# Dealing 16 experts to 11 instead of 13 row blocks of a mixture-of-experts stage, with trios cut into 32-column pieces

### What does this kernel compute?

```python
x = h.reshape(B * T, D)                          # D = 1024; 512 rows and 8 rows
gp = softmax(x @ w_rg);  g_idx = argmax(gp);  g_w = max(gp)         # one of 4 groups
el = take(( x @ w_re).reshape(-1, 4, 4), g_idx)                     # its 4 experts
tv, ti = top_k(el, 2);  tw = softmax(tv) * g_w                      # two of them
gates = sum(one_hot(g_idx * 4 + ti, 16) * tw)                       # 16 gates a row, two not zero
act = silu(x @ w_gate[e]) * (x @ w_up[e]) * gates[e]                # 1024 x 512 each, for 16 e
y = sum_e act @ w_down[e]                                           # 512 x 1024
```

### What does the change do?

The 16 experts fill 11 units. The letters of `KINDS` are one for each unit: S holds one expert in 128 rows, P two in 64 rows each, and A and B together three: one in 96 rows of A, one in 96 rows of B, and a shared one in the last 32 rows of each. A trio's matmuls are cut into pieces of 32 columns, so four for each step of 128 rows. By rank the first three experts have 128 rows, the next six 96, the last seven 64. `slot_plan` deals each load the buffer whose last use comes earliest. The second add of a unit takes its rows behind the first expert's, and all row adds skip indices past the last token, where padding rows were added to spare rows of `x_rows` before. The lists, keys and spill counts follow the new places. The diff, cut to its core:

```diff
@@ -54,10 +54,11 @@
 RSQRT_SEED = 0x5F3759DF
 SLOTS = 6
 SLOTS_MOE = 9
-SINGLES = 10
-UNITS = SINGLES + (EXPERTS - SINGLES) // 2
-HALF = P // 2
-PAIRED = (2, 6, 11)
+KINDS = "SSPABABABPS"
+UNITS = len(KINDS)
+SINGLES = KINDS.count("S")
+WIDE = KINDS.count("A") + KINDS.count("B")
+HALF, QUARTER = P // 2, P // 4
 FIXED = 2
 ABSENT = 1025.0
 LISTS = UNITS + FIXED
...
@@ -71,44 +72,91 @@
 BIG = 3.0e38
 
 
+def segments():
+
+    one, wide, small, q, shared, out, ranks = 0, SINGLES, SINGLES + WIDE, 0, None, [], {}
+    for kind in KINDS:
+        if kind == "S":
+            out.append([(q, slice(0, P), 0)])
+            ranks[q], one, q = one, one + 1, q + 1
+        elif kind == "P":
+            out.append([(q, slice(0, HALF), HALF), (q + 1, slice(HALF, P), HALF)])
+            ranks[q], ranks[q + 1], small, q = small, small + 1, small + 2, q + 2
+        elif kind == "A":
+            shared = q + 1
+            out.append([(q, slice(0, P - QUARTER), QUARTER), (shared, slice(P - QUARTER, P), HALF)])
+            ranks[q], ranks[shared], wide, small, q = wide, small, wide + 1, small + 1, q + 2
+        else:
+            out.append([(q, slice(0, P - QUARTER), QUARTER), (shared, slice(P - QUARTER, P), P - QUARTER)])
+            ranks[q], wide, q = wide, wide + 1, q + 1
+    return out, [ranks[q] for q in range(EXPERTS)]
+
+
+SEGMENTS, RANK_AT = segments()
+ADDS = sum(len(parts) for parts in SEGMENTS)
+
+
 def places_of(u):
 
-    q = u + sum(1 for pair in PAIRED if pair < u)
-    return [q, q + 1] if u in PAIRED else [q]
-
-
-def ranks_in_sequence():
-
-    one, two, out = 0, SINGLES, []
+    return [q for q, rows, first in SEGMENTS[u]]
+
+
+def last_unit_of(q):
+
+    return max(u for u in range(UNITS) if q in places_of(u))
+
+
+def pieces_of(u):
+
+    out = []
+    for q, rows, first in SEGMENTS[u]:
+        step = QUARTER if KINDS[u] in "AB" else rows.stop - rows.start
+        cuts = [slice(at, at + step) for at in range(rows.start, rows.stop, step)]
+        out += [(q, cut, cut is cuts[-1] and u == last_unit_of(q)) for cut in cuts]
+    return out
+
+
+def loads_in_order():
+
+    out = []
     for u in range(UNITS):
-        if u in PAIRED:
-            out += [two, two + 1]
-            two += 2
-        else:
-            out.append(one)
-            one += 1
+        new = [q for q in places_of(u) if not any(q in places_of(v) for v in range(u))]
+        out += [(q, j) for js in ((0, 1), (2,)) for q in new for j in js]
     return out
 
 
-def loads_in_order():
-
-    return [(q, j) for u in range(UNITS) for js in ((0, 1), (2,)) for q in places_of(u) for j in js]
+def slot_plan():
+
+    steps = [(0, 0), (0, 1)]
+    for u in range(UNITS):
+        steps += [(u + 1, 0), (u + 1, 1)] * (u + 1 < UNITS) + [(u, 2)]
+    last_use = [-1] * SLOTS_MOE
+    count = [1] * SLOTS + [0] * (SLOTS_MOE - SLOTS)
+    slot, load = {}, {}
+    for q, j in loads_in_order():
+        s = last_use.index(min(last_use))
+        slot[q, j], load[q, j] = s, count[s]
+        count[s] += 1
+        last_use[s] = steps.index((last_unit_of(q), j))
+    return slot, load, count, last_use
+
+
+SLOT, LOAD, LOADS, LAST_USE = slot_plan()
 
 
 def slot_of(q, j):
 
-    return loads_in_order().index((q, j)) % SLOTS_MOE
+    return SLOT[q, j]
 
 
 def load_of(q, j):
 
-    n = loads_in_order().index((q, j))
-    return n // SLOTS_MOE + (1 if n % SLOTS_MOE < SLOTS else 0)
+    return LOAD[q, j]
 
 
 def loads_of(s):
 
-    return sum(1 for q, j in loads_in_order() if slot_of(q, j) == s) + (1 if s < SLOTS else 0)
+    return LOADS[s]
 
 
 def const_layout():
...
@@ -628,7 +671,7 @@
                     unit(weights[j][bass.ds(l * EXPERTS + expert[q], 1)], s, load_of(q, j), l)
 
                 if l + 1 < DEPTH:
-                    for s in (3, 4, 5):
+                    for s in sorted((3, 4, 5), key=lambda s: LAST_USE[s]):
                         layer_weights(s, l + 1)
                     sp.wait_ge(ht_ps, l * UNITS + UNITS)
                     sp.sem_inc(tick, 1)
...
@@ -1016,9 +1059,8 @@
 
                     pe.wait_ge(hot_ok, l * LISTS + FIXED + u + 1)
                     for t in range(TILES):
-                        for rows in halves_of(u):
-                            mm = pe.matmul(bank[0][rows, u * PAY:(u + 1) * PAY], hot[:, u % 2, t, rows], pay[:, t, :],
-                                           start=(t == 0), stop=(t == TILES - 1))
+                        mm = pe.matmul(bank[0][:, u * PAY:(u + 1) * PAY], hot[:, u % 2, t, :], pay[:, t, :],
+                                       start=(t == 0), stop=(t == TILES - 1))
                     mm.then_inc(idx_ps, 1)
 
                 def gathered(u):
...
@@ -1045,11 +1087,11 @@
                         for q in places_of(u):
                             landed(q, j)
                     for k in ks:
-                        for q, rows in zip(places_of(u), halves_of(u)):
+                        for q, rows, frees in pieces_of(u):
                             s = slot_of(q, j)
                             mm = pe.matmul(bank[2 + 2 * b + j][rows, :], xe_t[:, b, k, rows],
                                            slots[s][:, k * F:(k + 1) * F], start=(k == 0), stop=(k == KC - 1))
-                            if k == KC - 1:
+                            if k == KC - 1 and frees:
                                 mm.then_inc(slot_used[s], 1)
                     if ks[-1] == KC - 1:
                         pe.matmul(bank[7][0:1, 0:1], ones[:, 0:1], ones[:, 0:1], start=True, stop=True)\
...
@@ -1072,12 +1114,12 @@
                     pe.wait_ge(y_ok, l * 2 * UNITS + u * 2 + 1)
                     for k in ks:
                         for j in range(2):
-                            for q, rows in zip(places_of(u), halves_of(u)):
+                            for q, rows, frees in pieces_of(u):
                                 s = slot_of(q, 2)
                                 mm = pe.matmul(bank[j][rows, :], hid_t[:, b, k, rows],
                                                slots[s][:, k * D + j * F:k * D + (j + 1) * F],
                                                start=(k == 0), stop=(k == FC - 1))
-                                if k == FC - 1 and j == 1:
+                                if k == FC - 1 and j == 1 and frees:
                                     mm.then_inc(slot_used[s], 1)
                     if ks[-1] == FC - 1:
                         pe.matmul(bank[2 + 2 * b][0:1, 0:1], ones[:, 0:1], ones[:, 0:1], start=True, stop=True)\
...
@@ -1464,13 +1506,14 @@
                 def add_rows(e):
                     b = e % 2
                     pool.wait_ge(y_ok, l * 2 * UNITS + 2 * e + 3)
-                    for i, rows in enumerate(halves_of(e)):
+                    for i, (q, rows, first) in enumerate(SEGMENTS[e]):
                         pool.wait_ge(y_add, adds_before(l, e) + 16 * i)
                         pool.sem_inc(tick, 1)
                         n, at = (P, UNITS + 1 + e) if i else (rows.stop, e)
                         pool.indirect_dma_start(out=x_rows[:, :],
                                                 out_offset=bass.IndirectOffsetOnAxis(ap=rows_g[0:n, at:at + 1], axis=0),
-                                                in_=ye[0:n, b, :], in_offset=None, compute_op=ALU.add)\
+                                                in_=ye[0:n, b, :], in_offset=None, bounds_check=TOK - 1,
+                                                oob_is_err=False, compute_op=ALU.add)\
                             .then_inc(y_add, 16)
 
                 gather(0)
...
@@ -1975,12 +2019,15 @@
                 v.tensor_reduce(ranks[:, 1, :], rival, AX, ALU.add)
                 v.drain()
                 tt(place, across(1), cs("rank_at").unsqueeze(2).to_broadcast([P, EXPERTS, EXPERTS]), ALU.is_equal)
-                v.tensor_scalar(ranks[:, 2, :], ranks[:, 1, :], SINGLES - 0.5, float(HALF), ALU.is_gt, ALU.mult)
+                v.tensor_scalar(ranks[:, 2, :], ranks[:, 1, :], SINGLES - 0.5, None, ALU.is_gt)
                 tt(t16[4], t16[1], ranks[:, 1, :].unsqueeze(1).to_broadcast([P, TILES, EXPERTS]), ALU.mult)
                 v.drain()
                 tt(rival, place, iota_e.unsqueeze(1).to_broadcast([P, EXPERTS, EXPERTS]), ALU.mult)
-                tt(key[:, :, :], key[:, :, :], ranks[:, 2, :].unsqueeze(1).to_broadcast([P, TILES, EXPERTS]), ALU.add)
-                v.drain()
+                v.scalar_tensor_tensor(ranks[:, 2, :], ranks[:, 1, :], SINGLES + WIDE - 0.5, ranks[:, 2, :],
+                                       ALU.is_gt, ALU.add)
+                v.drain()
+                v.scalar_tensor_tensor(key[:, :, :], ranks[:, 2, :].unsqueeze(1).to_broadcast([P, TILES, EXPERTS]),
+                                       float(QUARTER), key[:, :, :], ALU.mult, ALU.add)
                 v.tensor_reduce(ranks[:, 3, :], rival, AX, ALU.add)
                 v.tensor_reduce(few[:, 14, :], t16[4], AX, ALU.add)
                 v.drain()
...
@@ -1990,8 +2037,6 @@
```

(44 more changed lines are left out.)

### Where does the old version spend its time?

The page is one execution under the profiler, slowest core; times in us unless marked ns, Lnnn a source line. Parts: engine busy times, 40 slices in busy tenths (PEclk is TensorE's granted clock), DMA queues, the critical chain, the costliest instruction groups (busy, mean ns, idle before and its releaser), DMA issues.

```text
span 1447.7 us, 15259 instructions
## 1 busy us (share of the span) xinstructions
PE 1282.0 (89%) x4590; PEld 609.0 (42%) x4590; DVE 573.0 (40%) x1162; ACT 267.5 (18%) x1106; POOL 202.0 (14%) x159
## 2 busy tenths in 40 slices
PE   4989997899499999999568999978994999999993
PEld 3434454445244444444233444544542444444441
DVE  4569965632651110111047699665326411110100
ACT  2004553321100000000010136524101000000000
POOL 0005650000000111100100065500000011101101
PEclk9989997899689999999869899969995999999997
DMA  9602450592375999999880035406924479999973
GB/s 295 230 1 86 144 183 12 155 356 101 145 271 199 361 384 372 391 384 314 274 257 0 1 111 164 149 11 174 384 99 179 182 250 375 384 382 378 385 248 96
DMA packets 104464, 321.05 MB, mean 222 GB/s; under 512 B 10824, under 2 KB 11394, under 8 KB 104316
## 3 DMA queue, kind: packets, MB, share of 16 engines
q1 hardware_dynamic: 90880, 281.10, 52.4%
q0 software_dynamic: 8000, 24.26, 7.3%
q10 hardware_dynamic: 5500, 14.67, 2.7%
HBM read 296.94 MB, written 31.78 MB: 227 GB/s over the span
## 4 chain that ended last, share of the span: by engine, by line
PE 70%; DVE 17%; DMA 4%; issue 3%; DVEq 3%; SPq 1%; ACT 0%; POOLq 0%; POOL 0%; ACTq 0%
PE pair L1050 14%; PE pair L1077 11%; PE bank L1050 11%; PE pair L956 8%; PE pair L748 5%; PE bank L667 5%; PE pair L707 5%; DVE bank L1625 4%; DVE conv L1611 3%; DMA x_rows<-qk_t,rows_g 2%; PE bank L748 2%; DVE u_t L1510 1%; PE pair L821 1%; PE pair L824 1%; PE bank L891 1%
## 5 line engine op out<-in xcount | busy, mean ns | idle before, releaser
L1050 PE MATMUL pair<-ring,probs 128*128 128x512 f32 (+1 forms) x384 | 163.8, 613 | 2.0 <-DVE probs L1510 2.0
L1510 DVE TENSOR_TENSOR probs<-bank,vec_g 128x512 f32<-128x512 f32 x52 | 33.5, 686 | 304.4 <-PE bank L667 304.4
L1050 PE MATMUL bank<-ring,probs 128*128 128x512 f32 (+1 forms) x352 | 147.4, 614 | 0.0
L748 PE MATMUL pair<-ring,feat 128*128 128x512 f32 (+1 forms) x320 | 139.2, 622 | 1.6 <-ACT v_rows L1223 1.6
L1077 PE MATMUL pair<-ring,v_rows 128*128 128x512 f32 (+1 forms) x320 | 126.9, 594 | 1.9 <-DVE qk_t L2056 1.9
L707 PE MATMUL pair<-feat,ring 128*128 128x512 f32 x256 | 120.1, 633 | 9.1 <-DVE u_t L1510 8.0
L1471 POOL DMA_INDIRECT x_rows<-qk_t,rows_g x32 | 49.6, 1549 | 510.9 <-DVE qk_t L2056 437.1
L1625 DVE SCALAR_TENSOR_TENSOR bank<-u_t,conv_w,bank 128x512 f32<-128x512 f32 x142 | 107.2, 755 | 11.4 <-issue 0.9
L1050 PEld LDWEIGHTS pair<-ring,probs 128*128 128x128 f32 (+1 forms) x384 | 61.1, 177 | 68.6 <-issue 68.2
L1050 PEld LDWEIGHTS bank<-ring,probs 128*128 128x128 f32 (+1 forms) x352 | 58.4, 182 | 73.7 <-issue 73.4
L1460 POOL DMA_INDIRECT qk_t<-xn_rows,rows_g x26 | 28.1, 1081 | 416.3 <-DVE rows_g L1961 346.3
(11 more groups left out here) (279 smaller groups left out, 1639.0 us busy)
## 6 DMA issues: line engine op xcount, KB each, us to landing
ring<-in_w_gate SPq DMA_DIRECT2D x24, 2048.0 KB, 20.9
ring<-in_w_up SPq DMA_DIRECT2D x22, 2048.0 KB, 21.8
ring<-in_w_down SPq DMA_DIRECT2D x20, 2048.0 KB, 12.0
ring<-in_w_in SPq DMA_DIRECT2D x10, 2048.0 KB, 14.2
x<-in_cache_k SPq DMA_DIRECT2D x64, 256.0 KB, 3.4
x<-in_cache_v SPq DMA_DIRECT2D x64, 256.0 KB, 2.9
feat<-in_w_down SPq DMA_DIRECT2D x8, 2048.0 KB, 21.1
w_last<-in_w_gate SPq DMA_DIRECT2D x6, 2048.0 KB, 16.5
```

What stands on the lines that cost most here:

```text
L748: mm = pe.matmul(dst[j][rows_at(t, j), :], feat[:, k, cols(t)], ring[:, j, k * AW:(k + 1) * AW], start=(k == 0), stop=(k == KC - 1))
L1050: mm = pe.matmul(bank[2 + 2 * b + j][rows, :], xe_t[:, b, k, rows], slots[s][:, k * F:(k + 1) * F], start=(k == 0), stop=(k == KC - 1))
L1510: return v.tensor_tensor(out, in0, in1, op)
```

### What were the times without the change?

| | before |
|---|---|
| median of three runs | 1445.86 us |
| profiled execution, its own time | 1449.64 us |
| its span | 1447.7 us |
| TensorE busy | 1282.0 us (89%) |
| chain that ended last: TensorE, VectorE, DMA | 70%, 17%, 4% |
| HBM read, written | 296.94 MB, 31.78 MB |

### What happened to the run time?

The kernel now needs 3.6% less time.

The kernel after takes 1395.14 us, the median of four runs (1392.62 to 1395.97), against 1446.18 us for the kernel before on the same chip: a ratio of 0.9642, 95% interval 0.9626 to 0.9659, or 51 us less. The profiled execution has a span of 1393.2 us. The forecast was 1372 us with a range of 1350 to 1420.

The account below looks back on a forecast made before the run. TensorE was taken to bound the expert stage, capping the gain at 92 us; transfers would let through about 37 us a layer (15, 10 and 12), 74 us in all, giving 1372 us, 80% range 1350 to 1420.

Parts of the forecast that it names:

- Units keep their length, so the cap is 92 us: Expert stage: four overlapping 32-column pieces keep a unit at 22.9 us; two units fewer per layer save at most 92 us.
- The transfers would not let all of it through: Expert stage: a trio's nine weight loads take 51 us against 46 us of TensorE, so less than the cap arrives.
- Bounded adds save about 15 us of transfer a layer: Queue of gathers and row adds: dropping padding rows cuts 1,856 rows a layer to 1,040, about 15 us a layer.
- Dealing buffers as they come free starts loads some 10 us earlier: Weight loads: the load that waited 30.93 us from 417 starts some 10 us of transfer earlier.
- The last load's 12 us of slack can be used up: Last load, issued at 677.45, lands about 12 us before the preceding down step ends at 699.92; that slack is usable.
- 37 us a layer in the sum: Expert stage: gains from row adds, buffer dealing and last-load slack together, about 37 us a layer, 74 us in all.
- the two terms: Transfers in each layer: about 15 us from row adds without padding, some 10 us from buffers dealt as they come free.
- the tail stayed: Serial adds at the end: forecast to stay; no size given.
- Spill: Spill loop: one expert overflows in each layer, its serial work costs about 60 us each; time then near 1490 us.

### Why was the prediction right in kind and 23 us off in size?

The main cause: two units (blocks of 128 rows) fewer in each layer take 2 x 22.9 us from TensorE, but the weights then cannot be moved fast enough, and about 21 us a layer come back: 14.0 and 16.1 us of waits for weights in the two layers, and 7.5 and 4.8 us by which TensorE's steps behind these waits are slower. In the kernel after, the DMA engines ran full, at a share of 1.02 and 393 GB/s, from 448 to 636 us. With a quarter of the weights left out for all experts but the first two, and TensorE's work, the buffers and their order unchanged, the waits vanished, the stage from the first pair's gate on took 204.9 and 204.8 us in the two layers against 226.5 and 225.9, and the kernel took 1350.4 us, 0.9338 of the time before.

- **Units keep their length, so the cap is 92 us: right.** Four pieces of 32 columns run beside each other: 64 records in 6.92 or 6.99 us, where two pieces of 64 columns (32 records) took 7.02. The Trainium skill, TensorEngine Tiling (Array Packing), section Available Configurations, lists 128x32 as four tiles; the trace agrees with these times. With three quarters of the weights the cap was reached: that run was 96 us (0.0662 of 1449.5) under the kernel before. A small gain that the prediction did not have lies ahead of the units: from the first gate to the first pair's gate the kernel after took 45.7 and 47.3 us in the two layers, before 50.5 and 50.8; that fewer row lists are built there is a likely cause, not tried alone.
- **The transfers would not let all of it through: right.** What was said to become the limit did. In the kernel after, the gate loads that TensorE waited for landed 20 to 26 us after their issue, from a queue that was full. The Trainium skill, DMA: Bandwidth & Descriptors, section Specifications, gives about 358 GB/s from HBM for a core, as half of a stack's 716 GB/s; here, with one core running, the trace holds 393 GB/s over 188 us, and the measurement decides.
- **Bounded adds save about 15 us of transfer a layer: right for the engines, about half of it in time.** The queue of gathers and row adds took 105.7 us of the engines before and 71.1 us after, 17 us less a layer. With the bound taken out again, 1072 more rows a layer took 44 us more of the engines in the two layers together, and the kernel took 1416.4 us, 19 us more by the ratios. With thirteen units, and TensorE the limit, the bounded adds together with the new dealing were worth nothing (0.9988, interval 0.9968 to 1.0007).
- **Dealing buffers as they come free starts loads some 10 us earlier: wrong in size, and in what it is for.** The load that SyncE held up early in the stage went out some 23 us earlier (7.80 us for its row in place of 30.93). Dealt in turn, the same 11 units took 1533.6 us, by the ratios 137 us more than dealt by last use and 85 us more than the kernel before. A trio (three experts in two units) holds six buffers of nine, three of them over both units, and with a fixed turn a down load blocked SyncE for 36 us while the gates behind it were not issued. The dealing is no small extra to the trios; it is what makes them pay.
- **The last load's 12 us of slack can be used up: this step failed.** The sum took the landing of a layer's last expert load for the limit. Before, in the first layer, that load was issued at 677.45 and landed 10.2 us later, 12.3 us before the down step ahead of its own ended at 699.92. After, it was issued at 628.04 and landed 23.6 us later, at 651.6, while that step ended at 665.83: 14.2 us of slack, more than before. The waits come earlier, at gates of units with several experts (the last one ended at 617.5), when TensorE still has 48 us of its own work ahead. Counted from the first gate, the transfers ended 32.3 us sooner (290.4 to 258.1 us), more than the 25 us of the two terms, but none of the slack was gained: 32.3 less 1.9 is the 30.4 us by which the stage of the first layer shrank (302.6 to 272.3 us; 302.9 to 273.2 in the second). So of 37 us a layer in the sum 30 came: the two terms were 7 us too small, the slack gained nothing, and that these errors partly cancel is luck.
- **What was left out: the clock behind a wait.** After waits of a few us the next gate step took 8.80, 9.83 and 9.75 us instead of 6.9 to 7.0, with a mean granted clock of 0.73 to 0.84 in the stretches of 8 us that hold them, so partly at the lower of the two levels, 1.2 GHz. That is 7.5 us in the first layer; in the second these steps took 7.10, 9.91 and 8.61 us, 4.8 us more. With the waits this makes 21.5 and 20.9 us, and the run with three quarters of the weights was shorter by 21.7 and 21.0 us from the first pair's gate on. What a steady clock alone would give back is not shown: by argument, while the queue is full a faster step would only wait longer for the next load, and only the step behind the last wait (2.7 us in the first layer) is certain to count.
- **Outside of the stage:** twice 30 us is 60, and the spans differ by 54.5 us. In the profiled runs the second layer up to its first gate took 373.8 us against 366.7 before; with that code unchanged it took 367.3 to 369.1 us in the four experiments, so most of this is variation. The three serial adds at the end of the first layer took 24.2 us against 20.8: the tail stayed, as forecast, and gained nothing from the bound.
- **Spill: it did not happen.** There are 22 gathers and 38 adds, which is 11 and 19 for each layer and none of the spill loop.

The range held because, with no spill and with buffers that come free in time, the time had to lie between TensorE's cap (1354) and no gain, and the transfers' share was the only open size. That the dealing by last use kept the buffers coming was worth far more than the forecast gave it; without it the time would have lain outside the range.

### What carries over to other kernels?

When an engine that is the limit gets less work, count the next limit from the first moment it would be waited for, not from its last item: loads are used in order, and slack at the end is no help to a wait in the middle. When work is packed so that one unit holds more buffers for longer, look at the order in which buffers come free before the rate of transfer; a queue that issues in order turns one late buffer into idle engines. A full queue is not yet the limit: before the change it ran at a share of 1.02 and 388 GB/s (608 to 654 us) while TensorE waited for nothing. Savings in traffic were worth nothing here until traffic was the limit, and should be timed together with the change that makes it so.

### What did the runs show of the hardware that was not expected?

- A 4 KB row that is added in DRAM by an indirect DMA costs about twice a row of a plain load in time of the 16 engines: 34.6 us for 1632 rows fewer (before to after), and 44.2 us for 2144 more (bound taken out), is 21 ns a row both times, against 5.6 us for the 512 rows' worth of bytes of a 2.1 MB load, 11 ns. The rows in these differences are padding rows, added to spare rows of `x_rows`; adds of real rows were not timed alone.
- Four column pieces cost nothing over two in the matmul steps, as forecast, though the number of records doubles (6.92 to 6.99 us against 7.02). What was not foreseen is that a weight load shrinks far less than its columns: 110 ns on the trace at 32 columns, against 137 ns at 64 and 191 ns at 128.
